# The last block's attention over heads two by two, with the rotary parts of both heads' scores on the two row halves of the array

### What is the reference?

```
def causal_block_attention(q_nope, q_rope, k_nope, k_rope, v):
    scale = (Dn + Dr) ** -0.5                      # Dn = 128, Dr = 64
    key_idx = jnp.arange(S)                        # S = 512
    def one_block(args):                           # Q_BLOCK = 128 queries
        qn_b, qr_b, blk = args
        s = jnp.einsum('bhqd,bhkd->bhqk', qn_b, k_nope) + jnp.einsum('bhqd,bkd->bhqk', qr_b, k_rope)
        s = s.astype(jnp.float32) * scale
        q_idx = blk * Q_BLOCK + jnp.arange(Q_BLOCK)
        mask = key_idx[None, :] <= q_idx[:, None]
        s = jnp.where(mask, s, -jnp.inf)
        p = jax.nn.softmax(s, axis=-1).astype(v.dtype)
        return jnp.einsum('bhqk,bhkd->bhqd', p, v)
```

### What was edited?

Units are numbered by pairs of heads: the two heads' units of one query tile stand next to each other. TensorE works in steps of two units. A step transposes both units, then issues the scores of the step after next: the two 128-row products, then the two 64-row products, one on each half of the rows and each in its own bank. The value products of both heads stand together at the end of a pair. The other engines' helpers take the order of units as an argument; the second block's attention keeps its own (`head_by_head`).

```diff
+        head_by_head = lambda u: (u // TT, u % TT)
+        two_heads = lambda u: (2 * (u // (2 * TT)) + u % 2, u % (2 * TT) // 2)
+
         def attention_tensor(pe, h0, heads, parts, v_tok, rows):
-            u0 = TT * h0
-
-            def score(h, qt):
-                n = (qt + 1) * P
-                both = parts(h)
-                for j, (q, k) in enumerate(both):
-                    mm = nc.tensor.matmul(PS[:, qt, 0:n], q[:, qt * P:n], k[:, 0:n], start=j == 0, stop=j == len(both) - 1)
-                mm.then_inc(S["att_scores"], 1)
-
-            for qt in range(TT):
-                score(0, qt)
-            for h in range(heads):
-                for qt in range(TT):
-                    u = TT * h + qt
+            u0, last = TT * h0, TT * heads // 2
+
+            def scores(v):
+
+                for j in range(2):
+                    for u in (2 * v, 2 * v + 1):
+                        h, qt = two_heads(u)
+                        q, k = parts(h)[j]
+                        n = (qt + 1) * P
+                        mm = nc.tensor.matmul(PS[:, u % 4, 0:n], q[:, qt * P:n], k[:, 0:n], start=j == 0, stop=j == 1)
+                        if j:
+                            mm.then_inc(S["att_scores"], 1)
+
+            def outputs(p):
+                pe.wait_ge(S["att_turned"], u0 + 2 * TT * (p + 1))
+                if p:
+                    pe.wait_ge(S["att_heads"], h0 + 2 * p)
+                for h in (2 * p, 2 * p + 1):
+                    for kt in range(TT):
+                        mm = nc.tensor.matmul(PS[rows(h), 6 + h % 2, kt * P:], v_tok(h, kt), PT_[h % 2][:, kt, kt * P:],
+                                              start=kt == 0, stop=True, skip_group_check=kt > 0)
+                    mm.then_inc(S["att_out"], 1)
+
+            scores(0)
+            scores(1)
+            for v in range(last):
+                for u in (2 * v, 2 * v + 1):
                     pe.wait_ge(S["att_probs"], u0 + u + 1)
                     if u >= 2:
                         pe.wait_ge(S["att_turned"], u0 + u - 1)
-                    for kt in range(qt + 1):
-                        mm = nc.tensor.transpose(PS[:, 4 + u % 2, kt * P:(kt + 1) * P], PROB[:, qt, kt * P:(kt + 1) * P], ident)
+                    for kt in range(two_heads(u)[1] + 1):
+                        mm = nc.tensor.transpose(PS[:, 4 + u % 2, kt * P:(kt + 1) * P], PROB[:, u % 4, kt * P:(kt + 1) * P], ident)
                     mm.then_inc(S["att_turn"], 1)
-                    if h + 1 < heads:
-                        score(h + 1, qt)
-                pe.wait_ge(S["att_turned"], u0 + TT * h + TT)
...
+                if v + 2 < last:
+                    scores(v + 2)
+                if v % TT == TT - 1:
+                    outputs(v // TT)
...
         def attention_act(act, h0, heads, scale, dest, rows):
             units = TT * heads
             for u in range(units):
-                att_exp(act, h0, u, scale, u % TT, PROB[:, u % TT, :])
+                att_exp(act, h0, u, two_heads, scale, u % 4, PROB[:, u % 4, :])
                 if u:
-                    att_turned(act, h0, u - 1, 4 + (u - 1) % 2, PT_)
-                if u % TT == 2 and u >= TT:
-                    h = u // TT - 1
+                    att_turned(act, h0, u - 1, two_heads, 4 + (u - 1) % 2, PT_)
+                if u >= 2 * TT and u % (2 * TT) in (3, 5):
+                    h = u // (2 * TT) * 2 - 2 + (u % (2 * TT) == 5)
                     att_leave(act, h0, h, 6 + h % 2, dest(h), rows(h))
...
         def attention_dve(dve, h0, heads, scale):
             for u in range(TT * heads):
-                att_max(dve, h0, u, scale, u % TT)
+                att_max(dve, h0, u, two_heads, scale, u % 4)
                 if u:
-                    att_normalise(dve, h0, u - 1, PROB[:, (u - 1) % TT, :])
-            att_normalise(dve, h0, TT * heads - 1, PROB[:, TT - 1, :])
+                    att_normalise(dve, h0, u - 1, two_heads, PROB[:, (u - 1) % 4, :])
+            u = TT * heads - 1
+            att_normalise(dve, h0, u, two_heads, PROB[:, u % 4, :])
```

More of the change, by code:

```diff
@@ L2208, in attention_tensor, with att_exp @@
                         pe.wait_ge(S["att_turned"], u0 + u - 1)
-                    for kt in range(qt + 1):
-                        mm = nc.tensor.transpose(PS[:, 4 + u % 2, kt * P:(kt + 1) * P], PROB[:, qt, kt * P:(kt + 1) * P], ident)
+                    for kt in range(two_heads(u)[1] + 1):
+                        mm = nc.tensor.transpose(PS[:, 4 + u % 2, kt * P:(kt + 1) * P], PROB[:, u % 4, kt * P:(kt + 1) * P], ident)
                     mm.then_inc(S["att_turn"], 1)
-                    if h + 1 < heads:
-                        score(h + 1, qt)
-                pe.wait_ge(S["att_turned"], u0 + TT * h + TT)
[L2215 to L2224, removed]
+                if v + 2 < last:
+                    scores(v + 2)
+                if v % TT == TT - 1:
+                    outputs(v // TT)
+        def att_exp(act, h0, u, place, scale, bank, prob):
+            n = (place(u)[1] + 1) * P
             act.wait_ge(S["att_max"], TT * h0 + u + 1)
@@ L2227, in att_exp, with att_turned @@
                                  accum_out=ASUM[:, u:u + 1]).then_inc(S["att_exp"], 1)
-        def att_turned(act, h0, u, bank, pt):
-            h, qt = u // TT, u % TT
+        def att_turned(act, h0, u, place, bank, pt):
+            h, qt = place(u)
             act.wait_ge(S["att_turn"], TT * h0 + u + 1)
             if h >= 2 and qt == 0:
-                act.wait_ge(S["att_out"], h0 + h - 1)
+                act.wait_ge(S["att_out"], h0 + (h - 1 if place is head_by_head else h - h % 2))
             nc.scalar.activation(pt[h % 2][:, 0:qt + 1, qt * P:(qt + 1) * P], as_tiles(PS[:, bank, 0:(qt + 1) * P]),
@@ L2239, in att_leave, with att_max @@
             nc.scalar.activation(dest, PS[rows, bank, :], ACT.Copy).then_inc(S["att_heads"], 1)
-        def att_max(dve, h0, u, scale, bank):
-            qt = u % TT
+        def att_max(dve, h0, u, place, scale, bank):
+            qt = place(u)[1]
             dve.wait_ge(S["att_scores"], TT * h0 + u + 1)
@@ L2247, in att_max, with att_normalise @@
             nc.vector.tensor_scalar(ANM[:, u:u + 1], AMX[:, u:u + 1], -scale, None, ALU.mult).then_inc(S["att_max"], 1)
-        def att_normalise(dve, h0, u, prob):
+        def att_normalise(dve, h0, u, place, prob):
             dve.wait_ge(S["att_exp"], TT * h0 + u + 1)
             link(dve, "dve", nc.vector.reciprocal(AREC[:, u:u + 1], ASUM[:, u:u + 1]))
-            n = (u % TT + 1) * P
+            n = (place(u)[1] + 1) * P
             nc.vector.tensor_scalar(prob[:, 0:n], prob[:, 0:n], AREC[:, u:u + 1], None, ALU.mult
@@ L2258, in attention_act @@
             for u in range(units):
-                att_exp(act, h0, u, scale, u % TT, PROB[:, u % TT, :])
+                att_exp(act, h0, u, two_heads, scale, u % 4, PROB[:, u % 4, :])
                 if u:
-                    att_turned(act, h0, u - 1, 4 + (u - 1) % 2, PT_)
-                if u % TT == 2 and u >= TT:
-                    h = u // TT - 1
+                    att_turned(act, h0, u - 1, two_heads, 4 + (u - 1) % 2, PT_)
+                if u >= 2 * TT and u % (2 * TT) in (3, 5):
+                    h = u // (2 * TT) * 2 - 2 + (u % (2 * TT) == 5)
                     att_leave(act, h0, h, 6 + h % 2, dest(h), rows(h))
-            att_turned(act, h0, units - 1, 4 + (units - 1) % 2, PT_)
-            att_leave(act, h0, heads - 1, 6 + (heads - 1) % 2, dest(heads - 1), rows(heads - 1))
+            att_turned(act, h0, units - 1, two_heads, 4 + (units - 1) % 2, PT_)
+            for h in (heads - 2, heads - 1):
+                att_leave(act, h0, h, 6 + h % 2, dest(h), rows(h))
         def attention_dve(dve, h0, heads, scale):
             for u in range(TT * heads):
-                att_max(dve, h0, u, scale, u % TT)
+                att_max(dve, h0, u, two_heads, scale, u % 4)
                 if u:
-                    att_normalise(dve, h0, u - 1, PROB[:, (u - 1) % TT, :])
-            att_normalise(dve, h0, TT * heads - 1, PROB[:, TT - 1, :])
+                    att_normalise(dve, h0, u - 1, two_heads, PROB[:, (u - 1) % 4, :])
+            u = TT * heads - 1
+            att_normalise(dve, h0, u, two_heads, PROB[:, u % 4, :])
         half64 = lambda h: slice(64 * (h % 2), 64 * (h % 2) + 64)
@@ L2322, in moba_steps_act @@
             for u in (u0, u0 + 1):
-                att_turned(act, 0, u, 5 + u % 2, MPT)
+                att_turned(act, 0, u, head_by_head, 5 + u % 2, MPT)
                 if u + 2 < UNITS2:
-                    att_exp(act, 0, u + 2, 64 ** -0.5, 3 + u % 2, MPROB[(u + 2) % TT])
+                    att_exp(act, 0, u + 2, head_by_head, 64 ** -0.5, 3 + u % 2, MPROB[(u + 2) % TT])
                 if u and u % TT == 0:
@@ L2333, in moba_steps_dve @@
                 if u < UNITS2:
-                    att_max(dve, 0, u, 64 ** -0.5, 3 + u % 2)
```

(5 more changed lines are left out.)

### What does the profiler show before the change?

How to read it: one execution, slowest core, us unless ns; L and a number is a source line. 1 busy time by engine, 2 the same in 40 slices (tenths; PEclk the granted TensorE clock), 3 DMA queues, 4 the chain that set the end, 5 groups by cost and what they waited for, 6 DMA issues and landing times.

```text
span 3244.0 us, 35828 instructions
## 1 busy us (share of the span) xinstructions
PE 3153.3 (97%) x14634; PEld 1959.6 (60%) x14634; DVE 1371.9 (42%) x2564; ACT 599.2 (18%) x1240; POOL 1.4 (0%) x6
## 2 busy tenths in 40 slices
PE   8999999999999999999899999999999999999998
PEld 5855554334333333358696588888546444588887
DVE  4256530110110111155735354466363994264655
ACT  2143220110010010021444311002231002120001
POOL 0000000000000000000000000000000000000000
PEclk9999999999999999999998999999999999999999
DMA  6122369999999999941000222222202112122221
GB/s 268 63 78 82 108 253 404 428 428 429 429 428 429 428 429 428 429 176 64 27 1 24 81 78 91 92 85 100 78 27 75 71 71 74 74 86 97 78 78 52
DMA packets 43100, 585.39 MB, mean 180 GB/s; under 512 B 4768, under 2 KB 6816, under 8 KB 7648
## 3 DMA queue, kind: packets, MB, share of 16 engines
q1 hardware_dynamic: 42752, 582.45, 44.1%
q0 software_dynamic: 224, 1.18, 0.1%
HBM read 581.51 MB, written 2.10 MB: 180 GB/s over the span
## 4 chain that ended last, share of the span: by engine, by line
PE 86%; DMA 9%; DVE 3%; ACT 1%; issue 1%; SPq 0%; DVEq 0%; ACTq 0%
PE PS L482 20%; PE PS L294 12%; PE PS L1670 11%; PE PS L686 10%; DMA ring<-in_weights 5%; PE PS L1648 4%; DMA A<-in_weights 4%; PE PS L1246 3%; PE PS L374 3%; PE PS L1593 2%; PE PS L348 2%; PE PS L1634 1%; PE PS L1575 1%; PE PS L2198 1%; PE PS L1038 1%; PE PS L1203 1%
## 5 line engine op out<-in xcount | busy, mean ns | idle before, releaser
L482 PE MATMUL PS<-A 128*128 128x256 f32 x1336 | 298.4, 379 | 0.0
L1670 PE MATMUL PS<-ring,A 128*64 128x512 f32 x1248 | 284.8, 598 | 1.5 <-DMA ring<-in_weights 1.1
L482 PEld LDWEIGHTS PS<-A 128*128 128x128 f32 x1336 | 253.6, 190 | 35.6 <-issue 0.8
L294 PE MATMUL PS<-H,ring 128*128 128x512 f32 x544 | 234.4, 592 | 0.7 <-issue 0.7
L1752 DVE TENSOR_TENSOR A<-A,PS 64x512 f32<-64x512 f32 x64 | 44.1, 690 | 434.7 <-ACT A L1699 434.7
L482 PE MATMUL PS<-H,ring 128*128 128x256 f32 x784 | 185.3, 379 | 0.8 <-ACT A L1785 0.8
L1670 PEld LDWEIGHTS PS<-ring,A 128*64 128x64 f32 x1248 | 82.7, 136 | 168.0 <-issue 160.8
L294 PEld LDWEIGHTS PS<-H,ring 128*128 128x128 f32 x544 | 103.3, 190 | 130.3 <-issue 130.2
L1670 PE MATMUL PS<-A 128*64 128x512 f32 x784 | 178.4, 598 | 1.9 <-ACT A L1710 0.4
L686 PE MATMUL PS<-A 128*128 128x256 f32 x800 | 178.7, 379 | 0.0
L1648 PE MATMUL PS<-A 128*64 128x512 f32 x768 | 174.1, 598 | 3.3 <-DMA A<-in_weights 3.1
(11 more groups left out here) (534 smaller groups left out, 4071.5 us busy)
## 6 DMA issues: line engine op xcount, KB each, us to landing
ring<-in_weights SPq DMA_DIRECT2D x176, 2048.0 KB, 14.1
A<-in_weights SPq DMA_DIRECT2D x96, 2048.0 KB, 24.3
X<-in_x SPq DMA_DIRECT2D x1, 2048.0 KB, 12.9
H<-in_weights SPq DMA_DIRECT2D x1, 2048.0 KB, 13.4
A<-in_weights SPq DMA_DIRECT2D x2, 768.0 KB, 23.7
vec<-in_vec SPq DMA_DIRECT2D x1, 1047.0 KB, 11.1
A<-in_ctx SPq DMA_DIRECT2D x1, 1024.0 KB, 19.1
out_y<-X SPq DMA_DIRECT2D x2, 512.0 KB, 2.9
```

Of the source, the lines that this page charges most:

```text
L294: mm = nc.tensor.matmul(bank[:, 0:out_width], weight_tile(name, n), moving(k), start=k == 0, stop=k == k_tiles - 1)
L482: mm = nc.tensor.matmul(pair_bank(name, p, n), w[:, k, :], x[:, k, :], start=k == 0 and not more, stop=k == 3, skip_group_check=more)
L1670: mm = nc.tensor.matmul(PS[CAP * up:CAP * (up + 1), c % 2, :], XS[:, k, CAP * b:CAP * (b + 1)], expert_tile(slot, 8 * (k % 4) + 4 * up), s ...
```

### What were the times without the change?

| What | us |
|---|---|
| median of three runs | 3247.49 |
| the profiled execution, and its span | 3245.86, 3244.0 |
| busy over the span: PE, DVE, ACT | 3153.3, 1371.9, 599.2 |
| first score of the third block's attention begins | 2379.35 |
| VectorE's first mask addition begins | 2381.66 |
| TensorE's first transposition begins | 2385.20 |
| first product after the attention begins | 2456.02 |
| busy from 2378 to 2455 (77.0): PE, DVE, ACT | 73.01, 47.97, 34.29 |

### Did it help?

The kernel needs nearly the same time, 0.23% more.

The changed kernel takes 3255.91 us, the median of 14 runs (3254.69 to 3258.09); beside it the kernel before took 3247.35 us (median of 14, 3245.07 to 3253.22). The ratio is 1.0023, with a 95% interval of 1.0015 to 1.0030: 8.6 us slower. The forecast was 3249.5 us with a range from 3243.0 to 3254.0.

The account below looks back on a forecast made before the run. TensorE was taken to set the stage's pace, other engines following. Terms -12 + 14 + 2.5 were summed as about +3 us on a 77 us stage, near zero with full overlap; forecast 3249.5 us, range 3243.0 to 3254.0.

Parts of the forecast that it names:

- -12 + 14 + 2.5: Attention stage: TensorE work saved, idle time added in four pairs, waiting at the start; summed as about +3 us on 77 us.
- What TensorE saves: Attention scores: 5.9 us from fewer row changes plus 4.3 to 8.5 us from side-by-side rotary products; 10 to 14 us in all.
- What the waits cost: Transpositions waiting on VectorE: 1.1 us idle at each of two steps, 1.3 us at the widest; 3.6 us a pair, 14 us in all.
- What sets the step: Each odd unit's transposition waits for VectorE's maximum over scores just issued, then normalisation: about 1.6 us, against 0.2 to 0.3 us cover.
- The start: Attention's start: two steps of scores, not a whole head, cover VectorE's late start; 2.5 us more.
- The end: Attention's tail: it keeps its waits; no added time was given.
- The strongest way to the other side: VectorE's chain half as long, as the first head's score leads: 7 us idle against 14 saved, 3241.0 us; no separate chance.

### Why was the prediction wrong?

The main cause of the slowdown is the order of work that the pairing brought, not the side-by-side products, which did all that was hoped of them. TensorE now works in steps: it transposes two units, a unit being one head's tile of 128 queries, and then issues the scores of two later ones. The second transposition of a step waits for a normalisation on VectorE, and VectorE comes to that one only behind the maximum over scores that were issued just before the step. TensorE's idle time ahead of the transpositions went from 2.3 to 16.8 us. With VectorE doing two maxima and then two normalisations, and nothing else changed, the kernel took 3245.34 us instead of 3255.91; the kernel before took 3246.8 us beside it.

These waits were forecast nearly in full. As far as the traces show, what carried the time beyond the range is TensorE's clock, which the forecast left out.

- **The step that failed** is that the sum took every product at full clock. The clock stood at 1.00 all through the attention before, and I did not ask what idle time would do to it. After 3.2 us in which TensorE was busy for 1.31, the granted clock fell to 0.50, 1.2 GHz, and the last value products took 6.24 us instead of 4.58. With that idle time filled by 24 unused transpositions this fall was gone from the one trace taken, the attention was 2.1 us shorter (80.07 instead of 82.17), and the kernel's median 2.6 us lower. A second trace of the same changed kernel had one more such fall near the attention's start, and 84.98 us for the attention. The Trainium skill, TensorE: Matmul & The Clock Gate, What's actually happening, says that the gate passes pulses by how busy TensorE has been of late. The trace agrees at the attention's end; it doesn't near 44 us, where TensorE was busy 2.34 of 4 us in one trace of the changed kernel, whose clock fell, and 2.32 in one of the kernel before, whose clock did not.
- **At full clock the forecast held.** Of the kernels in the new order, one traced execution had none of these falls, the one with the idle time at the end filled: it took 3249.00 us, against a forecast of 3249.5, and its span was 3.2 us longer than that of the kernel before. It is the fastest of 11, and the other ten ran at a lower mean clock. That is partly luck. The terms as they were written, -12 + 14 + 2.5, make +4.5 us and not the +3 that stood behind them, and the forecast time was only 2.0 us above the kernel before. The traces give three terms of other sizes: 14.3 us saved instead of 12, 14.5 us of idle time added instead of 16.5, and a rest of 3.2 us that had no term at all, most of it the overlap of 0.17 us lost at each of 17 stops.
- **What TensorE saves** was forecast as 10 to 14 us, and the upper end is right. The scores of a pair of heads cost 7.93 us instead of 11.50, or 14.3 us less in four pairs. In the sizes of a step's two scores, 1.03, 1.66, 2.30 and 2.94 us, each further 128 keys costs 0.64 us, which is three half scores of 0.21, so the two rotary products take the time of one; the part that does not depend on size is 0.39 us, paid once for two scores. With the two heads' scores one after the other it was 0.79 us, twice as much. The Trainium skill, TensorEngine Tiling (Array Packing), Key Properties, says that a change of tiling mode drains TensorE and that different tiles can load and multiply in parallel. The trace agrees with the second, and shows a price of 0.39 us where the rows change, but not that a drain is the reason.
- **What the waits cost** was forecast as 3.6 us a pair, and the trace has 1.26 + 1.35 + 0.29 + 0.66 = 3.56 us. The sum is closer than its parts: the forecast had 1.1 us at each of two steps and 1.3 us at the widest (3.5 us, not 3.6), and the trace has more at the two and 0.95 us at the widest. What I left out is that a product's end no longer overlaps with the next when TensorE stops, which is about 0.7 us more a pair. A pair takes 18.7 us instead of 18.0.
- **What sets the step** was argued, and the runs bear it out. With the two rotary products one after the other, TensorE had up to 0.85 us more work in a step, and the wait behind it shrank from 1.35 to 0.49 us; the kernel was only 2.2 us slower, not 8.5. So what running side by side gave, 2.1 us a pair, was worth about 0.7 us a pair, because VectorE got its scores no earlier. With the scores wholly one after the other, 2.7 of 3.7 us a pair came back.
- **The start** was put at 2.5 us of waiting. The first two transpositions wait 1.46 + 0.91 = 2.37 us, but up to the end of the second head's value products the changed kernel loses only 0.3 us, as saved work stands against it. The end, which I said keeps its waits, loses more: no scores are left there to cover the widest step, and with the idle time filled the last two heads take 18.45 us against 16.80 before. In the whole attention at full clock this makes 80.07 us against 76.67: +3.4.
- **Not settled.** In both traces of the changed kernel, and in neither of the kernel before, the clock also falls near 44 us and near 2850 us. The first trace's 9.1 us are 2.0 before the attention, 5.5 in it and 1.6 behind it; the second's 12.0 are 1.9, 8.3 and 1.8. So about 3.6 us of the 9.1 lie outside the attention; how the medians' 8.6 us divide, no run shows. Near 44 us all these kernels have done the same work. With the idle time at the end filled neither fall is there, with VectorE's order turned both are, with both rotary products on one half only the first. Nor is the kernel before free of such losses: its 23 later executions run from 3244.85 us at a mean granted clock of 0.991 to 3255.74 us at 0.988, while all 14 of the changed kernel have 0.988 or 0.989. What decides it, I can't say, and no run here tells whether the change or chance does.

The strongest way to the other side that I named, half the idle time and 6.5 us gained, needed the first head's scores to lead. They do not: VectorE's mask over the first head's 512-key scores starts at 2412.88 us, 0.1 us after TensorE has gone on from both heads' scores, having stood idle for 1.79 us.

### What carries over to other kernels?

Before you count what a denser packing on one engine saves, ask which engine sets the step, and walk the wait list of the engine that is to wait: if its next piece needs something that stands, in another engine's program order, behind work on what was issued a moment ago, the saved time turns into idle time. Try the order on the other engine first: putting its two maxima ahead of its two normalisations was worth 10.6 us here, while running the rotary products side by side was worth 2.2 us under the order that waited. What it is worth under the better order, and what that order would do to the kernel before, was not run. Where a change puts idle time on a TensorE that was busy throughout, give the forecast room on the slow side for the clock, and look at the granted clock in the stretch and behind it.

### What did the runs show of the hardware that was not expected?

- Two fp32 products over 64 rows, each of two passes issued one behind the other, overlap in full on the two row halves: the pair of 512-key rotary products takes the time of one (a step's scores take 2.94 us, against 3.79 with both on the same half). I had allowed for anything from half of that to all of it.
- The clock fell to half for 6.8 us (2453.2 to 2460.0) though no idle stretch before it was longer than 1.4 us: TensorE was busy 1.31 of the 3.2 us before the fall in the first trace of the changed kernel. The same rhythm in the middle of the attention (3.6 us idle in 18.7) did not bring it down.
- How busy TensorE is does not alone tell whether the clock falls. In the kernel before it stayed at full speed through 4 us with TensorE busy 1.38 and one idle stretch of 2.62 us; behind the same idle stretch it fell in both traces of the changed kernel.
- The same changed kernel has a fall near the attention's start in one trace and not in the other. The trace with both rotary products on one half has it too, and so has the one with head after head.
